# Attention before its softmax loop: VectorE's order around the roots of the head norms, three modulation units among the turnings, and the place of the output weights in the queue

### What is the reference?

```python
def attention_mixer(h, w_in, ...):
    p = h @ w_in
    cq, ckv, k_pe, qkv_na = p[..., :o1], p[..., o1:o2], p[..., o2:o3], p[..., o3:]
    # latent heads: q = rms(cq) @ w_q_b, k, v = rms(ckv) @ w_kv_b, k_pe appended to every k
    q = rope_tail(rms_norm(q, q_norm_w), cos, sin)
    k = rope_tail(rms_norm(k, k_norm_w), cos, sin)
    mla_out = dense_bidirectional_attention(q, k, v, MLA_QK ** -0.5)
    # neighbourhood heads: 64 wide, windows of 8x16 tokens, learned bias
    q_na = rms_norm(qkv[:, :, 0], na_q_norm_w)
    k_na = rms_norm(qkv[:, :, 1], na_k_norm_w)
    na_out = neighbourhood_attention(q_na, k_na, qkv[:, :, 2], na_rpb)
    return jnp.concatenate([mla_out, na_out], axis=-1) @ w_out

for l in range(DEPTH):
    mod = (silu(c) @ ada_w[l] + ada_b[l])      # (6 * D) shifts, scales and gates
```

### Which lines change?

VectorE's program: the second query block's copies go between the first means and its scale; the projection copy and the third means go between the second means and their scale; the last projection copy goes ahead of the first near scale; and the first row maximum ahead of two of the turned copies. ScalarE copies the modulation row before its second square. TensorE runs units 18, 19 and 20 apart, among the turnings and scores, no longer in one block after the projection, and two turnings go between the first two scores. SyncE issues the output weights after unit 26, no longer after unit 27.

```diff
@@ sync
-                    load_units(sp, HEAD_UNITS + 3, HEAD_UNITS + 7)
+                    load_units(sp, HEAD_UNITS + 3, HEAD_UNITS + 6)
                     sp.dma_start(WOUT, w_out[0].rearrange("(k p) n -> p k n", k=KC)).then_inc(wout_in, 16)
-                    load_units(sp, HEAD_UNITS + 7, MOD_END)
+                    load_units(sp, HEAD_UNITS + 6, MOD_END)
@@ scalar
                     latent_kv_out(1)
+                    row_out(act, 1, banks[7], row0)
                     square_heads(act, 1)
-                    row_out(act, 1, banks[7], row0)
                     square_heads(act, 2)
                     square_heads(act, 3)
@@ vector
                     query_out(0)
                     head_means(dve, own, 0)
+                    query_out(1)
                     scale_latent(dve, own, 0)
-                    query_out(1)
                     head_means(dve, own, 1)
-                    scale_latent(dve, own, 1)
                     proj_out(0, 2)
                     head_means(dve, own, 2)
-                    scale_near(dve, 0)
+                    scale_latent(dve, own, 1)
                     proj_out(1, 2)
...
+                    scale_near(dve, 0)
                     head_turned_dve(dve, 0)
                     head_means(dve, own, 3)
-                    for i in (2, 4, 6):
-                        head_turned_dve(dve, i)
+                    head_turned_dve(dve, 2)
                     row_max(0)
+                    head_turned_dve(dve, 4)
+                    head_turned_dve(dve, 6)
                     scale_near(dve, 1)
                     row_max(1)
@@ tensor
                     project(0, 2, 4, KC)
                     multiply_units(pe, DVE_UNITS, DVE_UNITS + 2, banks[7], c_rep0)
                     project(1, 2, 4, KC)
-                    multiply_units(pe, DVE_UNITS + 2, HEAD_UNITS, banks[7], c_rep0)
...
                     for i in range(3):
                         turn_heads(i)
+                    multiply_units(pe, DVE_UNITS + 2, DVE_UNITS + 3, banks[7], c_rep0)
                     pe.wait_ge(proj_dve, 4)
                     turn_heads(3)
                     scores(0)
+                    turn_heads(4)
+                    turn_heads(5)
                     scores(1)
-                    for i in range(4, 8):
-                        turn_heads(i)
+                    multiply_units(pe, DVE_UNITS + 3, DVE_UNITS + 4, banks[7], c_rep0)
+                    turn_heads(6)
+                    turn_heads(7)
                     scores(2)
+                    multiply_units(pe, DVE_UNITS + 4, HEAD_UNITS, banks[7], c_rep0)
                     pe.wait_ge(hd_ready, 4)
                     for i in range(8, 12):
                         turn_heads(i)
```

### What did one profiled run look like?

One profiled execution on the slowest core, in us unless ns is written; L12 is line 12 of the kernel. 1 busy time (PEld: TensorE's weight loads), 2 busy tenths in 40 slices (PEclk: granted clock), 3 DMA queues, 4 the chain that ended last, 5 costly groups with the idle time before them and its releaser, 6 DMA issues. The chain is left out here.

```text
span 1502.7 us, 18758 instructions
## 1 busy us (share of the span) xinstructions
PE 1413.5 (94%) x6860; PEld 745.0 (50%) x6860; DVE 528.1 (35%) x1227; ACT 277.2 (18%) x539; POOL 32.7 (2%) x41
## 2 busy tenths in 40 slices
PE   5997879999999999999969998899999999999996
PEld 1435346544445454545449853644545454545453
DVE  1366424232323232222335962522323222222223
ACT  1025311111111111111112341211111111111111
POOL 3011000000000000000000000000000000000000
PEclk8999989999999999999989999899999999999998
DMA  9966764899999999999780475669999999999990
GB/s 350 355 238 213 311 241 194 336 405 419 418 408 415 409 418 413 410 420 409 325 320 29 155 263 220 266 271 400 416 420 396 422 417 401 422 418 413 409 404 30
DMA packets 88159, 510.93 MB, mean 340 GB/s; under 512 B 23736, under 2 KB 25831, under 8 KB 29359
## 3 DMA queue, kind: packets, MB, share of 16 engines
q1 hardware_dynamic: 84191, 507.81, 84.0%
q10 hardware_dynamic: 3552, 2.24, 0.5%
q0 software_dynamic: 368, 0.25, 0.1%
HBM read 507.20 MB, written 3.06 MB: 340 GB/s over the span
## 5 line engine op out<-in xcount | busy, mean ns | idle before, releaser
L1567 PE MATMUL bank<-ring,W 128*64 128x512 f32 x1056 | 241.1, 598 | 0.0
L1529 PE MATMUL bank<-ring,W 128*64 128x512 f32 x1088 | 239.3, 592 | 0.9 <-DVE W L1316 0.9
L1529 PE MATMUL bank<-ring,hT 128*64 128x512 f32 x1024 | 225.2, 592 | 0.0
L1409 PE MATMUL bank<-pick,split 128*128 128x256 f32 x1120 | 166.7, 292 | 0.0
L1374 DVE SCALAR_TENSOR_TENSOR split<-bank,W,split 128x512 fp32r<-128x512 f32 x132 | 99.1, 751 | 190.1 <-ACT split L1207 185.5
L1348 DVE TENSOR_TENSOR W<-W,bank 128x256 f32<-128x256 f32 x66 | 41.0, 621 | 353.8 <-ACT W L1197 353.8
L1529 PEld LDWEIGHTS bank<-ring,W 128*64 128x64 f32 x1088 | 78.9, 137 | 154.6 <-issue 154.6
L1529 PEld LDWEIGHTS bank<-ring,hT 128*64 128x64 f32 x1024 | 73.6, 137 | 146.2 <-issue 146.2
L1508 PE MATMUL bank<-split,pickT 128*128 128x512 f32 x528 | 140.7, 408 | 3.3 <-DVE split L1374 3.3
L1409 PEld LDWEIGHTS bank<-pick,split 128*128 128x128 f32 x1120 | 142.3, 190 | 1.0 <-issue 1.0
L1207 ACT ACTIVATE split<-bank,W 128x512 fp32r<-128x512 f32 x132 | 90.7, 687 | 244.3 <-PE bank L1567 244.3
(11 more groups left out here) (246 smaller groups left out, 1040.4 us busy)
## 6 DMA issues: line engine op xcount, KB each, us to landing
ring<-in_exp_w_gate SPq DMA_DIRECT2D x132, 1024.0 KB, 9.0
ring<-in_exp_w_up SPq DMA_DIRECT2D x132, 1024.0 KB, 11.4
ring<-in_exp_w_down SPq DMA_DIRECT2D x132, 1024.0 KB, 10.1
ring<-in_ada_w SPq DMA_DIRECT2D x48, 1024.0 KB, 6.8
ring<-in_pw_w SPq DMA_DIRECT2D x4, 2048.0 KB, 10.1
ring<-in_w_in SPq DMA_DIRECT2D x4, 1952.0 KB, 11.9
ring<-in_w_out SPq DMA_DIRECT2D x1, 4096.0 KB, 14.8
ring<-in_pw_w SPq DMA_DIRECT2D x1, 4096.0 KB, 16.5
```

Of the source, the lines that this page charges most:

```text
L1409: last = pe.matmul(bank[:, k * QS:(k + 1) * QS], h[:, t, kk * P:(kk + 1) * P], pick[:, v, t, :], start=(t == 0 and h is H_hi), stop=(t == ...
L1529: last = pe.matmul(banks[4][64 * b:64 * b + 64, :], xgT[v][:, k, c0:c0 + 64], gu(slot(2 * u + b), k), start=(k == 0), stop=(k == KC - 1))
L1567: last = pe.matmul(banks[6 + h][64 * b:64 * b + 64, :], UT[:, j, 64 * b:64 * b + 64], down(slot(2 * u + b), j, h), start=(j == 0), stop=(j ...
```

### How fast was the old version?

| what | us |
|---|---|
| time, median of 3 | 1505.33 |
| profiled execution, its own time | 1504.68 |
| its span in the profile | 1502.7 |
| TensorE busy in 80 to 100, 100 to 120, 120 to 140, 160 to 180 | 20.00, 11.82, 16.43, 13.07 |
| granted TensorE clock there | 1.00, 0.99, 0.84, 0.83 |
| VectorE: a query block's three copies | 1.01 + 0.28 |
| VectorE: copy of 128x512 (projection) | 0.69 |
| GpSimd: root of 16 values per partition | 2.90 |
| ScalarE: row copy, square of 1536 | 0.57, 1.48 |
| second latent means on VectorE, start | 102.64 |
| TensorE: one modulation unit (8 matmul records) | 1.06 to 1.07 |
| SyncE's last bias half issued; units 24 to 26 issued from | 113.47; 136.95 |
| DMA idle | 130.6 to 137.4, about 148 to 152 |
| VectorE's wait for the last output bank | 4.05, until 210.93 |

### What did the forecast say?

TensorE's attention-phase chain through VectorE, ScalarE and GpSimd was taken as the bound: 9 to 10 us before the loop and 6 us in it made 16 us less; minus 1 us taken off, this gave 1490 us, range 1484 to 1498.

### Faster or slower?

The kernel now needs 1.1% less time.

The changed kernel takes 1490.28 us (median of 4 runs, 1485.88 to 1494.87) beside 1505.69 us for the kernel before; the ratio is 0.9886, 95% interval 0.9858 to 0.9914. Its profiled execution took 1489.8 us, with a span of 1487.6 us.

What follows compares the result with a forecast made beforehand.

Steps and rivals of the forecast that it cites:

- VectorE stands for GpSimd's roots, and copies can fill the stand: Before the softmax loop: copies fill VectorE's 3.01 us waits per root, so the loop's first turning comes 9 to 10 us sooner.
- The steps on the way: Before the loop: second means about 2.8 us earlier; first turning near 108.5 instead of 112.97.
- The units among the turnings: Before the loop, on TensorE: three modulation units, 1.07 us each, now lie in holes such as the 4.58 us stand.
- ScalarE's row copy, put ahead of its second square: Before the loop: moving the copy ahead of the square frees TensorE's bank some 1.9 us sooner.
- The output weights ahead of unit 28: In the loop: issuing them one unit sooner removes TensorE's 6.71 us stand; 6 us counted, one lost again to unit 27 or 31.
- the restart: In the loop: after TensorE's stand for unit 28, its restart costs 1.94 instead of 1.06 us.
- The strongest way to the other side: Second bias half, issued some 6 us later, pushes units and output weights into the loop; TensorE stands as before, 1506 us.
- the 1 us taken off for shifted loads and a lower clock: On the whole 16 us gain: 1 us deducted, since shifted loads and a lower granted clock may bite.

### Why the time and the direction were right, and where the sum was not

Two of the four parts of the change made the gain. VectorE's new order takes 10 to 11 us out of the preparation of the heads (from the first latent head product to the loop's first turning), and the earlier place of the output weights takes about 7 us out of the softmax loop (from there to the output projection). Those two edits alone, on the kernel before, gave the whole gain: 1489.3 us beside 1507.51 for the kernel before, ratio 0.9884 (0.986 to 0.9909), beside 0.9886 for the full change.

**VectorE stands for GpSimd's roots, and copies can fill the stand: right.** VectorE's instructions run in order, so a copy placed behind a scale waits with it. Three stands of 3.01 us became 0.59, 0 and 0 us, and TensorE's 4.58 us for the last projection copy went. Preparation took 48.43 us before and 38.69 after, 9.74 us less where 9 to 10 were forecast. With VectorE's old order alone put back, it took 48.84 us. The steps on the way were a little smaller than forecast: counted from the first latent head product, the second means came 2.13 us sooner (about 2.8 forecast) and the first turning 4.07 us sooner (4.47 forecast). The Trainium skill, "Trainium Architecture — The Big Picture", section "What this means for kernel authors", calls the engines independent processors: "A matmul on TensorE doesn't block a copy on VectorE unless you put a semaphore between them." The trace agrees for VectorE and GpSimd: the root's 2.90 us cost VectorE 3.01 us where its next instruction needed the root, and copies ran beside the root where they came first.

**A gain that the prediction did not name: the clock behind the long stand.** In the kernel before, TensorE's stand of 4.58 us was followed by a granted clock of 0.50 (121 to 126 us); the eight score matmuls and sixteen turnings there took 3.75 and 2.94 us. Without the stand, in the run with VectorE's order and the queue edit alone, they took 1.96 and 1.91 us at 1.00. As an estimate from these rows, up to 2.8 of the some 11 us that preparation lost there are the clock's. The changed kernel's own trace paid some 1.5 us back, as its clock fell to 0.50 for a while during the first turning; the same orders at a clock of 1.00 took 37.19 us.

**The units among the turnings: the step that failed.** The prediction counted three modulation units as moved into holes of TensorE, as a part of the gain. With the three back in one block and all else as changed, preparation took 36.86 us, beside 37.19 us with them spread, both at a granted clock of 1.00. The units were in TensorE's way before only on paper: they ran ahead of the first turning, while VectorE's late copy set when the fourth could run. Spread out, they stand between the turnings themselves. At a clock of 1.00 VectorE waited 1.43 us for a turning that had a unit ahead of it, and 0.46 us for the same turning with the units in a block.

**ScalarE's row copy, put ahead of its second square: the mechanism was right, its worth was not.** TensorE's wait of 1.87 us for that copy went, as forecast, but the swap was not needed for it. With ScalarE's and TensorE's orders both left as before and VectorE's new, TensorE did not wait for it either, and preparation took 36.97 us. VectorE's order makes the square, and so the copy, early. And where VectorE's order was put back and the swap kept, the wait of 1.87 us was gone too, but TensorE stood 3.87 us at the first turning instead, and preparation took 48.84 us. So that wait was not what preparation waited for.

**The output weights ahead of unit 28: right, mis-sized by about 1 us.** The forecast was 6 us; the loop lost 7.30 (50.29 to 42.99). Of the terms, the stand of 6.71 us went, unit 28 took 1.06 instead of 1.94 us and the turning behind it 0.66 instead of 1.12 (the granted clock over the loop rose from 0.93 to 1.00), and unit 31's wait of 0.23 us went, against a new wait of 1.13 us at unit 27: 6.71 + 0.88 + 0.46 + 0.23 - 1.13 = 7.15. The forecast took the 1 us off and did not add the restart in full. With the queue edit alone on the kernel before, the loop took 43.10 us; with all but the queue edit it took 50.14. What changed is the lead: unit 28's load had been issued 2.27 us behind the 4 MB and was usable 15.60 us after its issue; now unit 27's is the first behind them, 9.69 us later than they are, and was usable 9.01 us after its issue. The Trainium skill, "DMA: Bandwidth & Descriptors", section "Queues, rings and completion order", says that each DMA engine takes the descriptors of a ring in order; by that rule the units behind the 4 MB wait for what is left of them. The trace agrees, with waits of 6.71 us at unit 28 before and 1.13 us at unit 27 after.

**The strongest way to the other side did not happen.** That was a late second half of the bias, with its loads pushed back into the loop. It was indeed issued late, at 122.69 instead of 113.47 (6.96 us later, counted from the first latent head product), behind the load of unit 23. The loop still had no wait for it, and units 24 to 26 came in time.

**The predicted time, 1490 us, met 1490.28, partly by offsets.** The marks show 17.04 us gained where 15 were forecast, and the 1 us taken off for shifted loads and a lower clock was not needed in the loop. Against that, the profiled execution reached the preparation 2.26 us later than before's, in unchanged code. The medians differ by 15.4 us.

**What stays open.** The queue edit alone moved the median by 3.2 us (ratio 0.9965, 0.9945 to 0.9986) and the engines' orders alone by 7.8 us (ratio 0.9949, 0.9922 to 0.9976), less than the 7.2 and 11.2 us of their own stretches, while the two together moved it by 15 to 18. The expert and convolution phases, with the same code, took from 1318.1 to 1327.4 us in the seven profiles, with the same 6216 matmuls: four took 1318.1 to 1319.6 us with TensorE busy 1268.2 to 1269.8, three (the queue edit alone, VectorE's order put back, the units in a block) took 1323.5 to 1327.4 with it busy 1272.7 to 1273.9. That scatter can cover the difference. Whether the start time of those phases has a part in it was not tried. The runs with VectorE's order put back and with the units in a block were made once each, so they rest on their traces and not on their times.

### What carries over to other kernels?

Look for stands of an in-order engine that waits for a slow neighbour's small result, and ask which of its independent later work others wait for. Here moving copies of 0.3 to 0.7 us each into the stands took about 10 us off, since TensorE waited for the copies and its clock fell behind the longest wait. Give a large transfer a lead on the small one behind it: here 4 MB cost the next unit 6.71 us with a lead of 2.27 us, and 1.13 us with a lead of 9.69 us. When a change has several parts, test each one alone: here two of the four parts gained nothing that the traces show.

### What did the runs show of the hardware?

The same instructions on TensorE ran at different granted clocks from run to run. In the changed kernel's trace the clock was 0.50 (the level of 1.2 GHz) from 112 to 114 us, after a stand of 2.16 us. The same code with the same stand of 2.16 us held 1.00 (2.4 GHz) in another run, and preparation took 37.19 us instead of 38.69. A unit's matmuls took 1.93 us at the low level (113.21 in the changed kernel) and 1.06 at the high one. So 1.5 us in a stretch of 38 says nothing of the order of the work unless the clocks are alike. A shorter stand was followed by the low level in one run too: 1.44 us ahead of unit 27, with VectorE's old order put back (the unit took 1.71 us), while 1.44 us ahead of unit 20 in the kernel before was not (1.06 us).

GpSimd's root took 2.90 us, except the third in each of the four traces with VectorE's new order, 3.54 us. There it ran beside the second latent scale on VectorE; the second root, beside a copy and the third means, kept 2.90. What lengthened it was not tried.
